# One-hots of the second index of half the tokens built on ScalarE, and 76 dot products instead of 64 beside the one-hots

## The edit

For the second group of four tokens of each block, VectorE no longer builds `hot_j`. ScalarE does, in two passes per token over 128 columns: |j − column| first, then relu(gate − gate x distance), which is the gate where the distance is 0 and 0 elsewhere. For this the negated gates are made once (`NAT`), and TensorE waits for a new semaphore (`hj_rdy`) before the second group. ScalarE's loop over the 44 blocks is now written out. `D_GATE` goes from 64 to 76, so that 84 dot products in place of 96 are left for blocks 60 to 121.

```diff
-D_GATE, D_LAST = 64, NB_E - 7
+D_GATE, D_LAST = 76, NB_E - 7
...
                         pe.wait_ge(hot_rdy, 4 * i + 2 * u + g + 1)
+                        if g == 1:
+                            pe.wait_ge(hj_rdy, 2 * i + u + 1)
                         pe.wait_ge(g_ev, 4 * i + 2 * u + g + 1)
...
             act.activation(AT[:, :], A[2][:, 0:NT], ACT.Copy).then_inc(tr_ah, 1)
+            act.activation(NAT[:, :], A[2][:, 0:NT], ACT.Copy, scale=-1.0).then_inc(tr_ah, 1)
...
+            def second_hots(m):
+
+                act.wait_ge(g_mm, 2 * m + 2)
+                for q in range(4):
+                    tok = TOK * m + 4 + q
+                    act.activation(hot_j[1][:, q, :], iota[:, :], ACT.Abs, bias=JT[:, tok:tok + 1], scale=-1.0).then_inc(hj_dist, 1)
+                act.wait_ge(hj_dist, 4 * m + 4)
+                for q in range(4):
+                    tok = TOK * m + 4 + q
+                    o = act.activation(hot_j[1][:, q, :], hot_j[1][:, q, :], ACT.Relu, bias=AT[:, tok:tok + 1],
+                                       scale=NAT[:, tok:tok + 1])
+                o.then_inc(hj_rdy, 1)
+
+            act.wait_ge(tr_ev, 4)
+            act.wait_ge(tr_ah, 2)
+            second_hots(0)
+            for m in range(Z_GATE):
+                cc, b = m // 4, m % 4
+                gelu(Z_LOOK + m, m % 2)
+                for g in range(2):
...
+                    act.activation(dst[:, TOK * b + 4 * g:TOK * b + 4 * g + 4, :],
+                                   A[2 * (b % 2) + g][:, :].rearrange("p (t j) -> p t j", t=4), ACT.Copy).then_inc(g_ev, 1)
+                if m + 1 < Z_GATE:
+                    second_hots(m + 1)
...
-            dve.wait_ge(tr_ah, 1)
+            dve.wait_ge(tr_ah, 2)
...
-                    dve.tensor_tensor(hot_i[g][:, :, :], iota[:, :].unsqueeze(1).to_broadcast((P, 4, P)),
+                    o = dve.tensor_tensor(hot_i[g][:, :, :], iota[:, :].unsqueeze(1).to_broadcast((P, 4, P)),
                                       IT[:, TOK * n + 4 * g:TOK * n + 4 * g + 4].unsqueeze(2).to_broadcast((P, 4, P)), ALU.is_equal)
-                    for q in range(4):
+                    for q in range(4 if g == 0 else 0):
                         tok = TOK * n + 4 * g + q
                         o = dve.tensor_scalar(hot_j[g][:, q, :], iota[:, :], JT[:, tok:tok + 1], AT[:, tok:tok + 1],
                                               ALU.is_equal, ALU.mult)
                     o.then_inc(hot_rdy, 1)
```

More of the change, by code:

```diff
@@ L223, in encoder_block @@
     assert e10 <= dd + 2 * row
-    (IT, JT, AT), e10 = lay(dd + 2 * row, [(n, [P, NT], F32) for n in ("i_t", "j_t", "a_t")])
+    (IT, JT, AT, NAT), e10 = lay(dd + 2 * row, [(n, [P, NT], F32) for n in ("i_t", "j_t", "a_t", "neg_a_t")])
     assert e10 <= dd + 8 * row
@@ L330, in encoder_block @@
         hot_rdy = sem("one_hots_ready")
+        hj_dist, hj_rdy = sem("hot_j_distances"), sem("hot_j_ready")
         g_mm = sem("g_ready")
@@ new lines, in _ @@
+            act.wait_ge(tr_ev, 4)
[5 more added lines that the diff above has]
+                for g in range(2):
+                    act.wait_ge(g_mm, 2 * m + g + 3)
+                    act.wait_ge(g_st[cc % 2], 16 * (cc // 2) + 16)
+                    dst = GB[cc % 2][:, :].rearrange("p (j t) -> p t j", t=CH)
+                    act.activation(dst[:, TOK * b + 4 * g:TOK * b + 4 * g + 4, :],
+                                   A[2 * (b % 2) + g][:, :].rearrange("p (t j) -> p t j", t=4), ACT.Copy).then_inc(g_ev, 1)
+                if m + 1 < Z_GATE:
+                    second_hots(m + 1)
```

## What the kernel has to compute

```python
sv, si = lax.top_k(s, PEER_TOPK)                     # two halves of 128 keys each
cidx = si[..., 0, :, None] * PEER_KEYS + si[..., 1, None, :]
top, pos = lax.top_k(cand, PEER_TOPK)
eidx = jnp.take_along_axis(cidx, pos, axis=-1)       # i * 128 + j
gates = jax.nn.softmax(top, axis=-1)
z = jnp.einsum('thed,td->the', expert_u[eidx], tb)
act = gates * jax.nn.gelu(z)
return jnp.einsum('the,thed->td', act, expert_v[eidx])
```

## Baseline

| | |
|---|---|
| median of 3 runs | 4375.26 us (4372.7 to 4377.05) |
| profiled execution: own time; span | 4379.74 us; 4378.2 us |
| PE, DVE, ACT, POOL busy | 4289.0, 3429.6, 1285.7, 929.6 us |
| one-hot matmuls, first and last load | 2405.0 and 2822.7 us |
| one-hot matmuls of the first two blocks begin at | 2405.20 and 2414.67 us |
| 2600 to 2820 us: granted TensorE clock; DMA | 1.00; 344 GB/s |

### Profiler output for the unedited kernel

One profiled execution on the slowest core, in us unless ns is written; L12 is line 12 of the kernel. 1 busy time (PEld: TensorE's weight loads), 2 busy tenths in 40 slices (PEclk: granted clock), 3 DMA queues, 4 the chain that ended last, 5 costly groups with the idle time before them and its releaser, 6 DMA issues.

```text
span 4378.2 us, 65630 instructions
## 1 busy us (share of the span) xinstructions
PE 4289.0 (98%) x24970; PEld 3925.1 (90%) x24970; DVE 3429.6 (78%) x4121; ACT 1285.7 (29%) x1230; POOL 929.6 (21%) x821
## 2 busy tenths in 40 slices
PE   8999999999999999999989999999999999999998
PEld 5788888989899888887779999999999999999998
DVE  5776665888888844645888999877776989999996
ACT  4222222222212232222223444422223323333333
POOL 0111101001001020010111333344441222222223
PEclk9999999999999999999999999999999999999999
DMA  6888886898998986899734888899998989999995
GB/s 220 307 286 308 288 312 225 266 292 283 290 290 281 327 307 207 291 300 350 251 119 168 322 340 343 336 393 366 368 366 306 350 328 368 357 378 374 370 347 189
DMA packets 397518, 1331.93 MB, mean 304 GB/s; under 512 B 29680, under 2 KB 203776, under 8 KB 281712
## 3 DMA queue, kind: packets, MB, share of 16 engines
q1 hardware_dynamic: 299312, 894.11, 58.8%
q0 software_dynamic: 63616, 396.32, 22.8%
q10 hardware_dynamic: 34496, 40.37, 2.6%
HBM read 1133.37 MB, written 331.42 MB: 335 GB/s over the span
## 4 chain that ended last, share of the span: by engine, by line
PE 84%; DVE 8%; issue 2%; DMA 1%; POOL 1%; ACT 0%; SPq 0%; DVEq 0%; POOLq 0%; ACTq 0%
PE bank L795 27%; PE bank L797 27%; PE bank L796 26%; DVE w_lo L1510 2%; DVE u_row L2032 1%; DVE hot_j L2042 1%; PE bank L895 1%; PE bank L902 1%; PE bank L1029 1%; POOL cand L698 1%; PE bank L871 1%; DVE hot_i L2038 1%; DMA u_row<-u_rows,z_index 0%; DMA w_raw<-u_blocks 0%; PE bank L893 0%
## 5 line engine op out<-in xcount | busy, mean ns | idle before, releaser
L795 PE MATMUL bank<-x_hi,w_hi 128*128 128x352 f32 (+2 forms) x5760 | 1948.0, 338 | 34.3 <-DVE w_lo L1510 25.8
L796 PE MATMUL bank<-x_lo,w_hi 128*128 128x352 f32 (+2 forms) x5760 | 1934.7, 336 | 0.0
L797 PE MATMUL bank<-x_hi,w_lo 128*128 128x352 f32 (+2 forms) x5760 | 1931.7, 335 | 0.0
L1114 ACT ACTIVATE w_hi<-w_raw 128x2048 fp32r<-128x2048 f32 x432 | 827.2, 1915 | 2010.8 <-PE bank L797 1911.0
L795 PEld LDWEIGHTS bank<-x_hi,w_hi 128*128 128x128 f32 x5760 | 1087.8, 189 | 139.5 <-issue 40.3
L1510 DVE TENSOR_TENSOR w_lo<-w_raw,w_hi 128x2048 fp32r<-128x2048 f32 x432 | 994.6, 2302 | 269.7 <-ACT w_hi L1114 267.2
L796 PEld LDWEIGHTS bank<-x_lo,w_hi 128*128 128x128 f32 x5760 | 1086.3, 189 | 84.7 <-issue 2.6
L797 PEld LDWEIGHTS bank<-x_hi,w_lo 128*128 128x128 f32 x5760 | 1086.7, 189 | 82.4
L795 PE MATMUL bank<-x_hi_o,w_hi 128*128 128x352 f32 x2048 | 661.6, 323 | 0.8 <-DVE z_stage L1931 0.8
L797 PE MATMUL bank<-x_hi_o,w_lo 128*128 128x352 f32 x2048 | 661.6, 323 | 0.0
L796 PE MATMUL bank<-x_lo_o,w_hi 128*128 128x352 f32 x2048 | 658.9, 322 | 0.0
(11 more groups left out here) (310 smaller groups left out, 2926.8 us busy)
## 6 DMA issues: line engine op xcount, KB each, us to landing
v_rows<-v_blocks SPq DMA_DIRECT2D x128, 1024.0 KB, 10.3
w_raw<-u_blocks SPq DMA_DIRECT2D x128, 1024.0 KB
w_raw<-v_blocks SPq DMA_DIRECT2D x128, 1024.0 KB
w_raw<-w_proj SPq DMA_DIRECT2D x112, 1024.0 KB
u_raw_a<-u_blocks SPq DMA_DIRECT2D x99, 1024.0 KB, 8.4
u_rows<-u_turned_a SPq DMA_DIRECT2D x396, 256.0 KB, 5.5
z_scratch<-z_stage POOLq DMA_DIRECT2D x128, 176.0 KB
g_scratch<-g_chunk SPq DMA_DIRECT2D x11, 2048.0 KB, 13.2
```

Source lines behind the costliest of these rows:

```text
L795: pe.matmul(dst, whi, xhi, start=start, stop=False)
L796: pe.matmul(dst, whi, xlo, start=False, stop=False)
L797: return pe.matmul(dst, wlo, xhi, start=False, stop=stop)
L1114: act.activation(WH[s][:, :], RAW[s][:, :], ACT.Copy).then_inc(w_hi, 1)
```

## Expected

The prediction took TensorE to bound the one-hot stage at 9.47 us a block. From 4375.26 us, 8.7 us gained less 1 for late gathers, put at about 7.5, gave 4367.5 us, 8 times in 10 between 4361 and 4375.

## Timing with the edit

The edit hardly moved the run time (+0.49%).

The changed kernel takes 4398.55 us (median; 4394.03 to 4402.12) against 4375.26 us: ratio 1.0049, 95% interval 1.0034 to 1.0063, slower by half a per cent. In the profiled execution (own time 4394.03 us, span 4392.5 us) the stage of the one-hots, from the scaling of block 16 to that of block 60, takes 449.81 us; before it took 425.16 us.

A forecast was written before the change was run, and what follows sets the result against it.

The forecast's parts named there:

- TensorE sets the pace at 9.47 us a block, and some 8.7 us are to be had: Stage of the one-hots: TensorE paces blocks at 9.47 us; 417.7 us against about 409 undisturbed leaves some 8.7 us.
- VectorE, less one group of hot_j, fits a second dot product into a block; ScalarE's eight passes fit too: One-hot blocks: VectorE at most 0.16 us over 9.47, releasing TensorE in time; ScalarE's passes fit its 5.16 us wait.
- the bound of 3.84: ScalarE, each one-hot block: eight passes over 128 columns take under 8 x 0.48 = 3.84 us, as 352 columns take 0.48.
- Twelve dot products fewer later bring little: Later stage: twelve dot products fewer bring little, as TensorE is busy 100.00 of 100 us there.
- One or two microseconds lost to late gathers: Stage of the one-hots: transfers rise from 344 to about 373 GB/s; late gathers or TensorE's added queue wait lose 1–2 us.
- The strongest way to the other side: One-hot stage: gathers delay VectorE 0.5 us in 44 blocks; TensorE loses up to 22 us; about 4389 us; no own chance.
- The rival that ScalarE's extra work slowed the stage: From the experiments, not the prediction: ScalarE's eight passes per block cost the time; stage stays near 450 us; no chance given.

## Afterwards

### Why the prediction was wrong

The main cause: gathered rows of `u` came late for VectorE's dot products, 24.3 us of waiting in nine places in the stage of the one-hots, because three buffers gave a gather too little time once blocks with two dot products followed one another while a 2 MB store of the table was under way. TensorE stopped for 20.4 us, and ran slower after the stops. With a fourth buffer for the rows and nothing else changed in what is moved or computed, the waits were 0 and the kernel took 0.9946 of the time before (0.9927 to 0.9965), against 1.0049 without it.

- **TensorE sets the pace at 9.47 us a block, and some 8.7 us are to be had.** Right. With ScalarE's one-hots alone the stage took 416.53 us instead of 425.16 us, 8.6 us less, and every block 9.46 or 9.47 us.
- **VectorE, less one group of hot_j, fits a second dot product into a block; ScalarE's eight passes fit too.** Right. Undisturbed blocks with two dot products took 9.47 us in place of 10.3 us. The passes took 1.24 + 1.65 us a block against the bound of 3.84, and TensorE never waited for them. The price behind the bound, less than the 0.48 us of 352 columns for 128, did not hold for each pass: a Relu took 480 ns in the median and 497 at most. The sum held because neighbouring passes overlap.
- **Twelve dot products fewer later bring little.** Right as the trace shows it: TensorE was busy 100.00 of 100 us there before and after, and with the twelve dot products moved alone the stretch from the scaling of block 60 to that of block 127 took 530.57 us against 531.59 us.
- **One or two microseconds lost to late gathers.** This is the step that failed, a term of the sum, put at 1 us and sized by the wrong quantity: the late gathers and what they brought on took 33.1 us. The mean rate (344 rising to about 373 GB/s, where the later stage stood at 374) says that the bytes fit, and they do: with four buffers the stage carried 382 GB/s with TensorE never idle. What decides is the time from the end of a dot product until VectorE is ready for the next one in the same buffer. Read off the timelines over the dot products beside the one-hots, it was at least 17.0 us before, where one-dot and two-dot blocks alternated for the most part; in the changed kernel 11.4 us at the least, and under 12 us eighteen times; with four buffers at least 16.6 us. A gather took 7.4 to 16.3 us from its issue to landing, 10.1 in the median; the 39 of them that met no 2 MB store took 11.3 us at the most. So 11.6 us is enough as a rule, and not when such a store shares the DMA engines: the gather that was wanted in block 32 started 0.8 us after its buffer came free and took 15.2 us, 16.0 in all against 11.7, and VectorE waited 4.4 us. Blocks 36, 40, 44 and 48 repeat this, with 4.3 to 4.4 us. With the twelve dot products moved alone, and VectorE slower for building all one-hots, the time was 12.4 us at the least, and the waits in the same five blocks were 3.3 to 3.5 us. With each store cut into four and spread, which made its packets smaller as well, the longest wait was 1.3 us and the stage took 423.59 us.
- **The strongest way to the other side** named this mechanism, 0.5 us a block, 22 us in all. The waits were near its size (24.3 us of VectorE's, 20.4 us of TensorE's), but it was written as an even loss in every block, and they came in a few large stops. That matters, as a large stop costs more than itself, and this way to the other side had no term for it: it came to 13.3 us of net loss (22 less 8.7), and the stage lost 24.65 us. Of the 33.1 us that the 44 blocks lie over 9.47 us each, the five stopped blocks hold 21.3 us, 19.2 us of them with TensorE at a stand, and the blocks right behind them hold 10.1 us in which TensorE was never idle. Their mean granted clock was 0.78 to 0.84, down to 0.50 over five microseconds; 9.47 us divided by these means is 11.3 to 12.1 us, and the blocks took 10.9 to 12.1 us. So VectorE did not hold TensorE up there, and the lower clock is the loss. The kernel before lay 8.48 us over 44 x 9.47 us and the changed kernel 33.13 us: the difference is the stage's 24.65 us, and the medians differ by 23.3 us.

The rival that ScalarE's extra work slowed the stage is out from both sides: with that work alone the kernel was faster (0.9966, 0.9954 to 0.9979), and with the twelve dot products alone, ScalarE untouched, it was slower (1.0058, 1.0039 to 1.0077), with waits of 3.3 to 3.5 us in the same five blocks.

How the two transfers meet shows in the DMA packets of the changed kernel's trace. From 2563 to 2567 us, with the gather issued at 2554.79 and the store issued at 2556.95 both under way, the gathers' queue had 72 packets of 8 KB and the store's queue 73 of 16 KB. By number they had equal shares, so the store moved two thirds of the bytes; the gather landed at 2570.02 and the store at 2570.19. The Trainium skill's page "DMA: Bandwidth & Descriptors", section "Queues, rings and completion order", says that a DMA engine takes turns, packet by packet, between the queues that have work for it. The trace agrees: 72 packets against 73.

What stays open is time outside the stage. The kernel with ScalarE's one-hots alone gained more by its median ratio (about 15 us, 9 to 20) than its stage shows (8.6 us). Its profiled execution is 17.4 us shorter than that of the kernel before: 8.6 us in the stage, 4.5 in blocks 60 to 127, where it kept the faster of the two paces described last below, and 5.7 behind block 127, less 1.4 lost ahead of the stage. The fourth buffer moved the medians by 46 us, from 23.3 us over the kernel before to 23.1 us under it. The stage gives 33.3 us of that, and blocks 60 to 127 another 5.6 us, in which the changed kernel waited 5.4 us for rows and the one with four buffers not at all. What makes the rest, no run tells.

### What to carry to other kernels

Before more prefetched work is moved into a stage, count the time from a buffer's release to its next use in the tightest succession that the schedule makes, and hold it against the slowest landing in that stage with its largest store in flight; the mean GB/s doesn't answer this. If the lead is too short, one more buffer can be worth more than the change itself: here it took the stage from 449.81 to 416.53 us and the kernel from 1.0049 to 0.9946 of the time before. Count a long stop of TensorE with the slower stretch after it: here five stops, 19.2 us, cost 31.4 us.

### What the runs showed of the hardware beside this

On ScalarE, Abs with a bias per partition over 128 columns took 394 ns in the median, and Relu with a bias and a scale per partition 480 ns; four in a row took 1.24 and 1.65 us, since neighbours overlap. Between Copy, Gelu, Abs and Relu no table was loaded in the stage. The Trainium skill's page "ScalarE: Activation LUTs", section "Table sets: the hidden batching unit", says that cheap functions such as these two are in every set; the trace agrees, with no table load from 2400 to 2855 us.

TensorE kept one of two paces in blocks 60 to 127 at a granted clock of 1.00, fixed for tens of blocks: 7.79 us a block (55 times before, 59 times with the dot products alone) or 7.68 us (55 times in the changed kernel, 61 times with four buffers), each to within 0.02 us. In the changed kernel it went from 7.79 to 7.68 behind a stop near 2935 us; with the stores spread it went the other way, from 7.68 to 7.79, behind a stop near 2907 us. It is worth about 7 us over these blocks, and no run here tells what chooses it.
